# Four-layer float32 block stack on one core: the FFN's first weight block on the unnormalised input in layers 0, 1 and 3, with its modulation loads placed anew

**Profiler page.** The page is one execution under the profiler, slowest core; times in us unless marked ns, Lnnn a source line. Parts: engine busy times, 40 slices in busy tenths (PEclk is TensorE's granted clock), DMA queues, the critical chain, the costliest instruction groups (busy, mean ns, idle before and its releaser), DMA issues.

```text
span 2078.2 us, 37055 instructions
## 1 busy us (share of the span) xinstructions
PE 2047.3 (99%) x14284; PEld 1884.2 (91%) x14284; DVE 1510.5 (73%) x2169; ACT 986.7 (47%) x1500; POOL 391.3 (19%) x284
## 2 busy tenths in 40 slices
...
GB/s 333 293 256 191 270 217 243 259 279 221 205 242 215 218 196 211 203 245 118 193 160 145 108 92 89 126 199 226 190 111 96 67 183 150 216 221 166 190 184 102
DMA packets 109739, 396.38 MB, mean 191 GB/s; under 512 B 12424, under 2 KB 13072, under 8 KB 109328
## 3 DMA queue, kind: packets, MB, share of 16 engines
...
## 4 chain that ended last, share of the span: by engine, by line
PE 84%; DVE 11%; DMA 2%; ACT 1%; issue 1%; POOL 0%; SPq 0%; DVEq 0%; ACTq 0%; POOLq 0%
PE bank L507 20%; PE bank L508 20%; PE bank L509 20%; DVE w_lo L1484 5%; DMA stage<-in_stream 2%; PE bank L632 2%; PE bank L631 2%; PE bank L630 2%; DVE stage L1505 2%; PE bank L693 1%; PE bank L696 1%; DVE rstd L1502 1%; PE bank L530 1%; PE bank L531 1%; PE bank L528 1%
## 5 line engine op out<-in xcount | busy, mean ns | idle before, releaser
L1484 DVE TENSOR_TENSOR w_lo<-stage,w_hi 128x1024 fp32r<-128x1024 f32 x536 | 712.4, 1343 | 423.2 <-ACT w_hi L1053 422.1
L1053 ACT ACTIVATE w_hi<-stage 128x1024 fp32r<-128x1024 f32 x536 | 565.6, 1059 | 847.3 <-PE bank L509 541.1
L507 PE MATMUL bank<-h_hi,w_hi 128*128 128x256 f32 (+1 forms) x2368 | 724.5, 306 | 7.2 <-DVE w_lo L1484 6.9
L509 PE MATMUL bank<-h_hi,w_lo 128*128 128x256 f32 (+1 forms) x2368 | 720.8, 304 | 0.0
L508 PE MATMUL bank<-h_lo,w_hi 128*128 128x256 f32 (+1 forms) x2368 | 720.7, 304 | 0.0
L507 PEld LDWEIGHTS bank<-h_hi,w_hi 128*128 128x128 f32 x2368 | 446.5, 189 | 35.9 <-DVE w_lo L1484 9.1
L508 PEld LDWEIGHTS bank<-h_lo,w_hi 128*128 128x128 f32 x2368 | 446.8, 189 | 21.1
L509 PEld LDWEIGHTS bank<-h_hi,w_lo 128*128 128x128 f32 x2368 | 446.3, 188 | 21.5
L1505 DVE SCALAR_TENSOR_TENSOR stage<-stage,cvec 128x1024 f32<-128x1024 f32 x192 | 259.6, 1355 | 11.6 <-DMA cols<-in_cols 8.7
L508 PE MATMUL bank<-f_lo,w_hi 128*128 128x256 f32 (+1 forms) x448 | 146.6, 327 | 0.0
L509 PE MATMUL bank<-f_hi,w_lo 128*128 128x256 f32 (+1 forms) x448 | 146.6, 327 | 0.0
...
## 6 DMA issues: line engine op xcount, KB each, us to landing
stage<-in_stream SPq DMA_DIRECT2D x728, 512.0 KB, 4.4
...
```

What stands on the lines that cost most here:

```text
L507: mm(out, w_hi[:, slot, w], xh[:, c, 0:T], start=first, stop=False)
L509: last = mm(out, w_lo[:, slot, w], xh[:, c, 0:T], start=False, stop=final)
L1053: A(w_hi[:, m % NR, :], stage[:, n % NS, :], ACT.Copy).then_inc(hi_ready, 1)
L1484: do(V.tensor_tensor(w_lo[:, m % NR, :], stage[:, n % NS, :], w_hi[:, m % NR, :].bitcast(F32), ALU.subtract), unit_done, done_value(n))
```

**Old kernel.**

- median of 3 runs: 2069.25 us (2066.23 to 2072.47)
- the profiled execution: 2080.02 us, of which the span of its instructions is 2078.2 us
- mean granted clock of PE: 0.995
- PE busy: 2047.3 us, 99%
- DVE busy: 1510.5 us, 73%
- ACT busy: 986.7 us, 47%
- POOL busy: 391.3 us, 19%

**Computes.**

```python
# layers 0 and 1
mod = (c_act @ ada_w[l] + ada_b[l])[:, None, :]
sh1, sc1, g1, sh2, sc2, g2 = jnp.split(mod, N_MOD, axis=-1)
...
x = x + g1 * token_mix(h, w_in[l], w_fourier[l], w_ret[l], w_out[l])
h = rmsnorm(x, norm2_g[l]) * (1.0 + sc2) + sh2
x = x + g2 * conv_ffn(h, ffn_up[l], conv_w[l], conv_b[l], ffn_down[l])

def conv_ffn(h, w_up, conv_w, conv_b, w_down):
    u = h @ w_up                                  # 1024 -> 5632
    u = sum(up[:, i:i + S] * conv_w[i] for i in range(3)) + conv_b
    a, b = jnp.split(u, 2, axis=-1)
    return (gelu(a) * b) @ w_down

# layers 2 and 3
h = h + g1 * mix
h = h + g2 * square(relu(modulate(rms_norm(h, norm2_g[l]), sh2, sc2) @ w_ff1[l])) @ w_ff2[l]
```

**Modification.** In layers 0, 1 and 3, h @ W for the first block is written as rstd * ((X*MUL) @ W) + shift @ W. The products of up0 (f0) now read `raw_hi` and `raw_lo`, the split of X*MUL, with 258 columns: 256 positions, and the shift twice as columns 256 and 257. PE does not wait for the norm there.

- ACT makes `raw_hi` (`raw_highs`: one small operation for the shift's columns and 8 for the chunks), DVE `raw_lo` (`raw_lows`, 1 + 8), the first half after the residual of wo0, the second after that of wo1.
- On PE, `norm_sums` stands between the second and the third unit of up0, and `fill_gap` is gone.
- The norm (`late_norm`) is still made, for up1 onward. On DVE three weight units (the fourth of up0, two of up1) stand ahead of it and one in its midst; up1 waits for h chunk by chunk.
- `scale_first` on DVE takes the four banks of up0: it copies the shift's column (128x1, `shifted`) and multiplies the 256 others by rstd into `tt`. `shift_scaled` on ACT adds `shifted` to `tt`, and the convolution of that block reads `tt` and no bank. In layer 3 the Relu reads `tt` and adds `shifted` as its bias.
- A bank of up0 is the one that wo1 wrote: up0's fourth group opens when DVE has taken the first result of wo1.
- SCHEDULE: no modulation unit stands ahead of a weight unit of up0 any more. Layer 0 has them from up1 (12 within up1 to up9, not 15 within up0 to up10), and three more ahead of units of dn0 and dn1. Layer 1 has 8 within ar1 to wo (it had 5), none in up0 to up2 (it had 3), and one every 8 units from up3 (every 6).

```diff
 SCHEDULE = [
-    (0, "k0", 0, 2, [(0, j) for j in range(4, 12)]), (0, "up0", 1, 3, [(1, j) for j in range(4)]),
-    (0, "dn0", 4, 1, [(1, 4), (1, 5)]), (1, "in", 5, 2, [(1, j) for j in range(6, 12)]),
-    (1, "ar1", 0, 4, [(2, 0), (2, 1)]), (1, "up3", 0, 6, [(2, 2)]), (1, "dn0", 0, 3, [(2, 3)]),
+    (0, "k0", 0, 2, [(0, j) for j in range(4, 12)]), (0, "up1", 0, 3, [(1, 0), (1, 1), (1, 2)]),
+    (0, "dn0", 0, 2, [(1, 3)]), (0, "dn0", 8, 1, [(1, 4), (1, 5)]), (1, "in", 5, 2, [(1, j) for j in range(6, 12)]),
+    (1, "ar1", 0, 2, [(2, 0)]), (1, "wr1", 0, 3, [(2, 1)]), (1, "up3", 0, 8, [(2, 2)]), (1, "dn0", 0, 3, [(2, 3)]),
...
 # PE, layers 0 and 1 (layer 3 alike with f0)
                 output_products(L, hh, hl, S, lambda pair: pe.wait_ge(s["mm_ready"], 2 * L + pair // 2 + 1))
-                norm_sums(L, "n2")
-                fill_gap(L, "up0", 16)
-                feature_block(L, "up0", hh, hl, S, h_ready(L, "n2"), after_norm=(L, "n2"))
+                feature_block(L, "up0", raw_hi[L], raw_lo[L], S + 2, raw_ready(L), before={2: lambda: norm_sums(L, "n2")})
                 for b in range(1, FC // 2):
-                    feature_block(L, f"up{b}", hh, hl, S, nothing)
+                    feature_block(L, f"up{b}", hh, hl, S, h_ready(L, "n2") if b == 1 else nothing)
...
 # ACT
+            def raw_highs(layer, ready, chunks):
+                if 0 in chunks:
+                    ready(0)
+                    A(raw_hi[layer][:, :, S:S + 2], MOD[:, layer % 2, 0, 3 * DC:4 * DC].rearrange("p (c t) -> p c t", t=1).to_broadcast([P, DC, 2]),
+                      ACT.Copy).then_inc(s["raw_hi"], 1)
+                for c in chunks:
+                    ready(c)
+                    A(raw_hi[layer][:, c, 0:S], X[:, 0, c, :], ACT.Copy,
+                      scale=MUL[:, layer % 2, 0, 1, c:c + 1]).then_inc(s["raw_hi"], 1)
+            def late_norm(layer, ready, n):
+                advance(n - 3)
+                for chunks in (range(DC // 2), range(DC // 2, DC)):
+                    raw_highs(layer, ready, chunks)
+                    squares(layer, "n2", ready, chunks)
+                    advance(1 if chunks[0] else 2)
+                advance(2)
+                root(layer, "n2")
+                highs(layer, "n2", behind=(3,))
+            def shift_scaled(layer, g, n):
+                wait_taken(act, g)
+                A(tt[:, n, S:T2], tt[:, n, S:T2], ACT.Identity, bias=shifted[:, n:n + 1]).then_inc(s["scaled_ready"], 1)
+                act.wait_ge(s["scaled_ready"], 4 * layer + n + 1)
...
 # DVE
+            def late_norm(layer):
+                advance(3)
+                norm(layer, "n2", behind=(4,))
+            def scale_first(layer, name):
+                for n in range(4):
+                    g = grp(layer, name, n)
+                    wait_filled(dve, g)
+                    do(V.tensor_scalar(shifted[:, n:n + 1], bank_of(g)[:, S:S + 1], 1.0, None, ALU.mult))
+                    settle()
+                    take(V.tensor_tensor(tt[:, n, S:T2], bank_of(g)[:, 0:S], rstd[:, 0:S], ALU.mult), g)
...
+                if layer != 2 and name[:2] == "wo":
+                    settle()
+                    raw_lows(layer, range(4 * nb, 4 * nb + 4))
...
-                norm(L, "n2")
-                advance(1)
+                late_norm(L)
                 for b in range(FC // 2):
-                    g0 = most_of(L, f"up{b}")
+                    if b:
+                        g0 = most_of(L, f"up{b}")
+                    else:
+                        scale_first(L, "up0")
```

101 lines of the change are left out of this document (74 added, 27 removed).

**After the run.** New time over old: 1.0043, so close to no change.

| | before | after |
|---|---|---|
| median | 2072.47 us (2066.23 to 2076.52, 5 runs) | 2082.51 us (2079.11 to 2085.44, 5 runs) |
| ratio after to before | | 1.0043, 95% interval 1.0027 to 1.0059 |
| span of the profiled execution | 2078.2 us | 2080.5 us |
| granted clock | 0.995 | 0.992 |

The changed kernel is 0.43% slower, +8.9 us with an interval of 5.6 to 12.2; +6.8 was forecast. PE's busy time alone doesn't tell it: it has fallen by 12.7 us from that of the earlier trace rows, and the kernel is slower all the same.

A forecast was written before the change was run, and what follows sets the result against it. PE, busy 99%, bounds the kernel; its dead time ahead of up0 would return before up1.3. Layer 0 +4.2, layer 1 +3.1, layer 3 -0.7, extra columns +0.2: +6.8 us, 2069.25 to 2076.0 us, range 2056 to 2086.

The forecast's parts named there:

- The chain: ACT and DVE work from the residual to w_lo of up1.3: layers 0 and 1 2.3 us late, layer 3 0.7 early.
- R: Start of DVE's first residual operation in each layer, from which the forecast counts its times.
- DVE without idle time: Sign of being right: DVE has no idle time from the residual to up1.3.
- The baseline in layer 0: In the kernel before, layer 0's up1.3 starts at R + 33.3, against which the new w_lo is 2.3 us late.
- The drift in layer 0: up2 to up9, DVE setting the pace at 11.59 us a block against PE's 11.35: 8 x 0.24 = 1.9 us.
- Layer 1's moved units: Three modulation units moved into ar1 to wo, 7.9 us of DVE less 4.2 idle: wo ends 3.7 later.
- the last rival: Layer 1, ar1.2 and wr0.2: modulation meets POOL, which stretches DVE's operations; +12.3 us, 2081.6; chance 0.17.
- Layer 1's chain: Layer 1: w_lo of up1.3 done at R + 33.3, against a start at R + 31.0 before; 2.3 us late.
- What was given back: Layer 1: stops at 779.10 and 835.18 go, 4.5 us back; with 1.6 for the clock, -2.9 from up1.3 to dn0.
- Layer 3: w_lo of up1.3 (f1.3) done at R + 30.7, against a start at R + 31.4 before: -0.7 us, no clock charged.
- The 1.6: Layer 3's low-clock cost by the Trainium skill's rule, left out of the main sum; with it the sum is +8.4.
- 258 columns: PE's extra work in up0 (f0): 288 matmuls with 2 columns more, taken as +0.2 us.

The follow-up runs named there:

- runs 4 and 5: 4: changed kernel with ACT's w_hi of up0.1 ahead of the squares, ratio 1.0020 to before; 5: changed kernel with only modulation units moved, ratio 1.0017.
- before_again: The kernel before, unchanged, profiled once more; one run, no ratio given.
- before_moved_mods: The kernel before with only layer 1's sixteen modulation units moved, seven of them into dn0 and dn1; ratio 0.9983 to before.
- only_layer3: The change made in layer 3 alone, layers 0 and 1 and SCHEDULE as in the kernel before; ratio 0.9989 to before.
- schedule_only: The kernel before with nothing changed but SCHEDULE, taken from the changed kernel; ratio 1.0004 to before.
- before_spread: The kernel before with only its modulation units spread over other places in layers 0 and 1; ratio 0.9982 to before, median 2069.96 us.

**Why the prediction came out, and where it didn't.**

**What held.** The bound: PE's dead time ahead of up0 is won and lost again before up1.3, for want of one w_lo. The chain: R + 35.6, R + 33.3 and R + 30.7 were forecast for that w_lo, and R + 35.6, R + 33.4 and R + 30.2 are in the trace (R = 274.69, 742.03, 1884.75). The stops: 5 to 6, 4 to 5 and 2 us against 5.90, 4.56 and 1.25, and 2.49 inside up0.0. That DVE's work sets it more than ACT's order is shown by runs 4 and 5: taking 2.4 us of DVE's work out moves up1.3 by 2.3, taking ACT's squares out of the way by 1.1, though DVE had waited 2.61 us there. DVE without idle time, which I named as a sign of being right, was not seen: ACT's part of the chain, which the forecast has in it, leaves DVE idle for 4.8 us. R in layers 1 and 3, and the w_lo of f1.3:

```profile
742.03 1.66 DVE L1738 SCALAR_TENSOR_TENSOR X<-bank,MOD,X 128x256 f32<-128x256 f32 x4
...
1884.75 1.66 DVE L1738 SCALAR_TENSOR_TENSOR X<-bank,MOD,X 128x256 f32<-128x256 f32 x4
...
1913.66 2.36 DVE L1535 TENSOR_TENSOR w_lo<-stage,w_hi 128x1024 fp32r<-128x1024 f32 x2 [1.53 <-ACT w_hi L1063]
```

**The baseline in layer 0** was a late one, and the forecast took it for the rule. PE's stop ahead of the norm's sums and the 4 us from there on (columns as in the earlier trace rows), first in the profile of before, then in before_again:

```profile
281.27 0.69 PE L646 MATMUL bank<-ssum,mean_D 128*128 128x256 f32 x2 [2.28 <-POOL ssum L2026]
...
281.20:285.20 4.00, 3.93 (x13) 3.30 (x14) 2.23 (x4) 2.50 (x5) 0.00 (x0) 0.57 0.66 219
```

```profile
279.59 0.67 PE L646 MATMUL bank<-ssum,mean_D 128*128 128x256 f32 x2 [1.98 <-POOL ssum L2026]
...
279.50:283.50 4.00, 3.91 (x27) 3.69 (x28) 3.21 (x5) 3.00 (x6) 0.00 (x0) 1.00 0.65 222
```

With the clock at 0.57 up1.3 started at R + 33.3. In before_again, before_moved_mods and only_layer3, which have the same layer 0, it started at R + 31.7, 31.1 and 31.7, and the inversion waited 0.79 us, not 2.46. Against these the new chain is about 4 us late and not 2.3. That +2.3 came out as +2.5 is luck: both are counted from the same late profile.

**The drift in layer 0** (+1.9) was wrong. DVE's 11.59 us a block are no pace that it must keep. In after the same blocks lie 11.4 us apart, PE has no stop from 316 to 415, and DVE is idle for 12 of these 99 us; schedule_only runs them in 11.1. What took the term's place is the clock, which I had counted at 1.6 and covered: it costs 2.5 behind a stop of 5.90 us. The sum of the layer was right for a wrong reason.

**Layer 1's moved units** (+3.7, bounds 0 to 9.9) were +7.7, of which 1.2 is spacing. I let them fill DVE's idle time of 691 to 728. The first of them stands earlier, before ar1.2, beside POOL:

```profile
684.45 2.67 DVE L1553 SCALAR_TENSOR_TENSOR rstd<-stage,cvec 128x512 f32<-128x512 f32 x1
...
687.16 0.69 DVE L1553 SCALAR_TENSOR_TENSOR rstd<-stage,cvec 128x512 f32<-128x512 f32 x1
...
687.89 3.27 DVE L1556 SCALAR_TENSOR_TENSOR stage<-stage,cvec 128x1024 f32<-128x1024 f32 x1
```

```profile
683.31 3.26 POOL L2148 TENSOR_TENSOR q<-q,g 128x1024 f32<-128x1024 f32 x1
...
687.74 2.34 POOL L2150 TENSOR_TENSOR r_lo<-q,r_hi 128x1024 fp32r<-128x1024 f32 x1 [1.17 <-ACT r_hi L1249]
```

DVE's first and third operations end 0.55 and 1.08 us after POOL's; alone they take 0.69 and 1.22 us, so they got on with it only when POOL was about done. The unit takes 6.65 us for the 2.6 that it takes alone. PE stops for 4.49 us and loses 2.1 more to the clock. This is the last rival's mechanism, in one place of the two that it named; I gave it 0.17. The Trainium skill's page "SBUF — State Buffer" (section "Who interferes with whom") has a DVE operation with two inputs in SBUF and a GpSimd one that reads SBUF shut each other out, and the rows agree.

**Layer 1's chain** (+2.3) was +0.9. The w_lo was as late after R as forecast, but R lay 5.1 us before the end of wo and not 3.6: DVE had a lead, as PE had been held up in ar1. **What was given back** there (-2.9) was -3.0 by luck, and -0.5 with the spacing taken out: the clock cost 2.2 for 1.6, and a stop of 1.78 us came in front of dn0 (880.40), while matmuls at the closer spacing hid both. **Layer 3** (-0.7) was -1.2, or some -0.6 with the spacing taken out and the 258 columns counted, and no clock was lost after 1.25 us. The 1.6 that I set beside it by the Trainium skill was my reading: the page ties the slow clock to idleness that has lasted for a time, not to any stop, and this row, with a clock of 1.00, doesn't test it. **258 columns** cost 0.120 us a matmul, start to start, against 0.1133 or 0.1178 for 256: 0.6 to 1.9 us for 288, where I had 0.2. **scale_first** took 2.1 us for four pairs, not 2.4.

In all, +6.8 for +8.9, with the mechanism right and the largest error in layer 1's moved units. That the sum came so near owes something to luck: the drift that wasn't there stood in for a dearer clock, and the late baseline in layer 0 and the closer spacing in layer 1 hid losses.

**What stays open:** a version with the old order in layers 0 and 1, the spread modulation, and in layer 3 the new order with its units ahead. By the table, with the 258 columns counted, it should be some 3 us below before_spread. It was not run.
